# Two layers on one core: where the memory's keys of head 0 are projected

## The chip, the cores and the metric

The kernel runs on one core of one Trainium2 chip. The metric is device time in microseconds (us) of one execution; less is better. In what follows PE is TensorE (matmuls; its weight loads are listed as PEld), DVE is VectorE, ACT is ScalarE, POOL is GpSimd, and SP is the engine that issues most DMAs.

## The reference, cut to what matters

Two transformer layers on 512 tokens of width 1024. The first has three parts, token mixers, attention to a memory of 256 tokens, and a gated feed-forward network. The change touches the start of the first part and the memory's keys in the second.

```
def rms_norm(x, g):
    xf = x.astype(jnp.float32)
    y = xf * lax.rsqrt(jnp.mean(xf * xf, axis=-1, keepdims=True) + NORM_EPS) * g.astype(jnp.float32)
...
        n = rms_norm(h, norm_mix[l])
        h = h + token_mixers(n, positions, w_in[l], ...)
        n = rms_norm(h, norm_mem[l])
        mem_n = rms_norm(mem, norm_mem_kv[l])
        h = h + memory_cross_attention(n, mem_n, w_mem_q[l], w_mem_kv[l], w_mem_o[l])
...
def memory_cross_attention(n, mem_n, w_q, w_kv, w_o):
    q = (n @ w_q).reshape(B, S, MEM_HEADS, MEM_HEAD_DIM)
    k, v = jnp.split(mem_n @ w_kv, 2, axis=-1)
    k = k.reshape(B, M, MEM_HEADS, MEM_HEAD_DIM)
    ...
    s = jnp.einsum('bshd,bmhd->bhsm', q, k).astype(jnp.float32) * (MEM_HEAD_DIM ** -0.5)
```

A norm is a gain per channel and a scale per token. The scale of a memory token can be applied before the projection of its key or after it.

## The kernel before

Activations lie with channels on the 128 partitions: x is 8 chunks of 128 channels by 512 tokens (`hT`), the memory 8 chunks of 128 by 256 (`memx`). Every projection is done as three matmuls for each 128x128 block: weight and input are each split into a rounded part and the rest (`wH`, `wL`; `nH`, `nL`), and high times high, high times low and low times high are added up (`three`, L589 to L591). Of an input the high part is a copy made by ACT (`high`, L1295), the low part a subtraction on DVE (`low`, L1720).

**The weight stream.** Nearly all weights come as one stream of slots of 512 KB in the order of the table `STREAM`. SP loads slot n into one of four places of `ring`, POOL splits it into `wH` and `wL` (`split`: a one-column `tick` L540, the high part L541, the low part L543), PE multiplies. There are two pairs `wH`, `wL`; slots 2 and 3 of the program alone go into a pair of their own (`earlyH`, `earlyL`). From slot 4 on, POOL waits before it splits slot n until n-1 slots have been multiplied, whatever place the slot goes to:

```
split(r, n + 1, RAW * n + r + 1, RAW * n + r - SPL + 1, wH[:, r % SPL, :], wL[:, r % SPL, :])
```

The fourth argument is the count of multiplied slots that is waited for: for slot 4 it is 3.

**The start.** SP loads x in four pieces of 512 KB (L509), then slot 0, waits until the last piece of x has landed, and loads slots 1 to 3 (L514). ACT squares x's chunks into `mix_sq` (L1481) and DVE the last one (L2134); DVE adds them in pairs (`mix_pair`, L2128) and prepares five small tables (`lower_bounds`, L1806 to L1810). PE sums over channels with each 128x128 piece of `mix_sq` as the weights and one column of ones (L964). ACT and DVE make one over the root (`ocol`), PE spreads it over the partitions (L970), and then come, for each of 8 chunks, DVE's scaled chunk (L2141), ACT's `nH` and DVE's `nL`. The stage "head0" follows: its first two slots are multiplied together, chunk by chunk as these come (`project_two`), the next two one after the other (j2 and j3), and then the recurrence of four heads with the projections of the later heads beside it.

**The memory stage, "mem0".** While "mix_out" is projected, DVE and ACT make the normed memory `mnH`, `mnL`. "mem0" then has eight steps: j0 and j1 project two chunks of keys of head 0 (128x256 outputs, copied to `mk`), j2 and j3 two chunks of values, j4 and j6 two chunks of queries (128x512), j5 and j7 turn the values. After j1 PE also sums the squares of h for the queries' scale (`norm_sum`), which DVE inverts into `rstd` (L1741).

Of the kernel before, what the change touches and what calls it, by code (L numbers as in the profile page):

```python
# [76 lines left out]
MIX = [1, 1, 1, 0] * (DC // 2)  # L77
MEM_HEAD = [1, 1, 1, 1, 1, 0, 1, 0]
HEAD = [1, 1, 1, 1, 0]
STREAM = [  # L80
    ("head0", HEAD), ("head1", HEAD), ("head2", HEAD), ("head3", HEAD), ("q_a", [1] * 4),
    ("q_turn", [0] * 2), ("k_a", [1]), ("q_turn2", [0] * 2), ("g_first", [1]), ("v_a", [1, 0]),
    ("k_turn", [0]), ("g_rest", [1] * 3),
    ("rec_mix", MIX), ("att_mix", MIX), ("mix_out", [1] * DC),
    ("mem0", MEM_HEAD), ("mem1", MEM_HEAD), ("mem2", MEM_HEAD), ("mem3", MEM_HEAD), ("mem_o", [1] * DC),
    ("up", [1] * (2 * FC)), ("down", [3] * DC),
# [151 lines left out]
def build(nc, stream, xT, memT, pos, vecs, ident_d, const_r, const_a, const_d, sink_d, relb_d, gvec, x1_d, out_d):  # L238
    with ExitStack() as ctx:
# [56 lines left out]
        cR = place("cR", [P, COLS_R], F32R)  # L296
        top[0] += 4 * (2 * LQ - S - P)
        qT = place("qT", [P, HG_HEADS, S])
# [33 lines left out]
        earlyH = place("earlyH", [P, RAW - SPL, BLK * P], F32R, at=early0)  # L332
        earlyL = place("earlyL", [P, RAW - SPL, BLK * P], F32R, at=early0 + 4 * (RAW - SPL) * BLK * P)
        posi = place("posi", [P, RUN], I32, at=sq0)
        ang = place("ang", [P, RUN], at=sq0 + 4 * RUN)
# [119 lines left out]
        def c_d(name, a, b):  # L455
# [50 lines left out]
        @block.sync  # L506
        def _(sp):
            for c in range(0, DC, 2):
                sp.dma_start(hT[:, c:c + 2, :], xT[:, c:c + 2, :]).then_inc(ld_x[c // 2], 16)  # L509
            slots = stream.rearrange("(n r) p m -> n r p m", r=RAW)  # L510
            for r in range(RAW):
                if r == 1:
                    sp.wait_ge(ld_x[-1], 16)
                sp.dma_start(ring[:, r, :], slots[0, r]).then_inc(landed[r], 16)  # L514
            with sp.Fori(0, FULL - 1) as n:
                for r in range(RAW):
                    sp.wait_ge(split_done, RAW * n + r + 1)
# [39 lines left out]
        def _(pe):  # L557
# [400 lines left out]


            pe.wait_ge(ones_set, 2)  # L960
            for p in range(DC // 2):
                pe.wait_ge(mix_added, p + 1)
                for i in range(ST):
                    last = mm(bank(7)[:, i:i + 1], mix_sq[:, 2 * p, P * i:P * i + P], ones[:, 0:1],  # L964
                              start=p + i == 0, stop=p == DC // 2 - 1 and i == ST - 1)
            last.then_inc(sum_done, 1)
            pe.wait_ge(ld_id, 16)
            pe.wait_ge(r_made, 1)
            for i in range(ST):
# [64 lines left out]
            def mem_step(h, j):  # L1034
                stage, k0 = f"mem{h}", TURNED[f"mem{h}"]
                if j in (5, 7):
                    c = (j - 5) // 2
                    turn_chunk(stage, 2 + c, j, k0 + c, 2)
                elif j < 4:
                    project(stage, j, 1, mn_parts, MEM)  # L1040
                else:
                    project(stage, j, 1, n_parts, inputs="mem" if h == 0 and j == 4 else None)

            pe.wait_ge(nl_made, SPLIT["memory"] + DC)
            for j in range(8):
                mem_step(0, j)
                if j == 1:
                    norm_sum("mem")
# [7 lines left out]
            def mem_terms(h, i, keys):  # L1056
                if i == 0:
                    for j in (6, 7):
                        out_of_bank(pe, FIRST[f"mem{h}"] + j)
                return [(mq[:, 2 * h + b, P * i:P * i + P], mk[:, 2 * h + b, :]) for b in range(2)]  # L1060

# [168 lines left out]
        def _(act):  # L1230
# [258 lines left out]
            act.dma_start(posi[:, :], pos).then_inc(ld_pos, 16)  # L1489
            highs("mix", nH, DC)  # L1490
            for j in range(3):
# [43 lines left out]
            def mem_out(h, j):  # L1535
                stage, k0, c = f"mem{h}", TURNED[f"mem{h}"], 2 * h + j % 2
                if j < 2:
                    copy_out(stage, j, mk[:, c, :], lambda b: b[:, :MEM])
                elif j < 4:
                    raw_out(stage, j, k0 + j - 2, MEM)  # L1540
                elif j in (5, 7):
                    c = 2 * h + (j - 5) // 2
                    turned_out(stage, j, k0 + (j - 5) // 2, mv[:, :, P * c:P * c + P], MEM)

            mem_out(0, 0)
            deviation("mem")
            for j in (1, 2, 3, 5, 7):
                mem_out(0, j)
# [141 lines left out]
        def _(dve):  # L1690
# [505 lines left out]
            def mem_query(h, b):  # L2196
                bk, free = product(f"mem{h}", 4 + 2 * b)
                V.tensor_tensor(mq[:, 2 * h + b, :], bk, rstd[:, :], ALU.mult).then_inc(free, 1)
# [290 lines left out]
def weight_stream(a):  # L2489
# [45 lines left out]
    for h in range(HG_HEADS):  # L2535
        cs = slice(P * h, P * h + P)
        parts[f"head{h}"] = np.concatenate([blocks(w[:, cs]) for w in (fz_f, fz_b, q_r, i_r)], 0)
    for h in range(MEM_HEADS):
        cs = slice(256 * h, 256 * h + 256)
        parts[f"mem{h}"] = np.concatenate([blocks(w[:, cs]) for w in (mem_k, mem_v, a["w_mem_q"][0])], 0)  # L2540
    out = [parts[name] for name, need in STREAM if sum(need)]
# [51 lines left out]
```

## Time and profile before

| | |
|---|---|
| timed runs | 1502.7 us median of 3 (1501.58 to 1502.85) |
| span of the profiled execution, first to last instruction | 1500.9 us |
| busy: PE, PEld | 1454.4 us, 1147.4 us |
| busy: DVE, POOL, ACT | 934.2 us, 832.0 us, 453.0 us |
| first matmul of head0 | at 20.77 us |
| start of head0's third slot (j2) | at 34.90 us |
| first matmul of mem0 | at 493.80 us |

The profile has no time of its own for the profiled execution beside its span; the median of the timed runs is 1.8 us above that span. PE is busy for 97% of the span, but a busy PE is not one at its peak: a matmul counts as busy until its modelled end, so one reads the distance from one start to the next. Times in the rows below are microseconds from the start of the span.

### The profile page before, as it was taken

Reading aid. Unit: us, or ns where it says so; the run is one execution under the profiler, and the core shown is the slowest. Engines: PE = TensorE matmul, PEld = TensorE weight load, DVE = VectorE, ACT = ScalarE, POOL = GpSimd, SP = SyncE. Lnnn points to the kernel's source line nnn. Section 1 sums busy time; section 2 is a strip of 40 time slices with the busy share of each in tenths; the row PEclk is TensorE's granted clock in tenths of the full one; section 3 lists DMA queues with packets and bytes.
Section 4 is the critical chain, followed back from the end, with each engine's and each line's share of the span. In section 5 each row is a group of like instructions: output and inputs, shape, how many; then the busy total and the mean of one; then the engine's idle time right before and its main releaser. Section 6 shows DMA issues by size and latency. Waiting matters only on the chain.

```text
span 1500.9 us, 19989 instructions
## 1 busy us (share of the span) xinstructions
PE 1454.4 (97%) x6986; PEld 1147.4 (76%) x6986; DVE 934.2 (62%) x1877; ACT 453.0 (30%) x888; POOL 832.0 (55%) x675
## 2 busy tenths in 40 slices
PE   6999999999999899999999999999999999999998
PEld 5777777676788788687888888887867777667887
DVE  4557798687238431568776765233777897686146
ACT  3555442366223111321010101011343334364112
POOL 4533323433666777266767777776755434444663
PEclk9999999999999999999999999999999999999999
DMA  6121111221332333132333333334224531322331
GB/s 222 57 71 43 43 43 43 65 62 57 109 91 95 113 112 108 47 98 85 99 98 98 99 91 106 98 112 136 85 85 144 106 89 51 115 74 92 114 96 65
DMA packets 37018, 135.61 MB, mean 90 GB/s; under 512 B 4296, under 2 KB 4552, under 8 KB 36296
## 3 DMA queue, kind: packets, MB, share of 16 engines
q1 hardware_dynamic: 33264, 121.13, 26.6%
q10 hardware_dynamic: 3672, 13.35, 3.4%
q8 instruction: 56, 0.92, 0.3%
q14 instruction: 26, 0.21, 0.0%
HBM read 127.64 MB, written 6.82 MB: 90 GB/s over the span
## 4 chain that ended last, share of the span: by engine, by line
PE 83%; DVE 8%; issue 3%; ACT 2%; POOL 1%; PEld 1%; DMA 0%; PEldq 0%; ACTq 0%; SPq 0%; POOLq 0%; DVEq 0%
PE pair L589 23%; PE pair L591 22%; PE pair L590 22%; PE pair L876 3%; PE pair L904 3%; DVE X L1888 2%; PE pair L888 2%; PE pair L806 1%; POOL wL L543 1%; DVE lev L1897 1%; DVE dx L2044 1%; POOL wH L541 1%; ACT E L1343 0%; DMA hT<-xT 0%; PE pair L793 0%
## 5 line engine op out<-in xcount | busy, mean ns | idle before, releaser
L543 POOL TENSOR_TENSOR wL<-ring,wH 128x1024 fp32r<-128x1024 f32 x221 | 541.0, 2448 | 18.4
L589 PE MATMUL pair<-nH,wH 128*128 128x512 f32 x1048 | 420.3, 401 | 8.4 <-DVE nL L1720 3.3
L591 PE MATMUL pair<-nH,wL 128*128 128x512 f32 x1048 | 409.7, 391 | 0.0
L590 PE MATMUL pair<-nL,wH 128*128 128x512 f32 x1048 | 409.6, 391 | 0.0
L540 POOL TENSOR_TENSOR tick<-tick 128x1 f32<-128x1 f32 x223 | 57.2, 257 | 632.1 <-PE pair L591 622.5
L589 PEld LDWEIGHTS pair<-nH,wH 128*128 128x128 f32 x1048 | 197.3, 188 | 69.6 <-issue 19.7
L541 POOL TENSOR_SCALAR wH<-ring 128x1024 fp32r<-128x1024 f32 x221 | 235.8, 1067 | 0.0
L591 PEld LDWEIGHTS pair<-nH,wL 128*128 128x128 f32 x1048 | 197.4, 188 | 42.2
L590 PEld LDWEIGHTS pair<-nL,wH 128*128 128x128 f32 x1048 | 197.6, 189 | 40.2 <-issue 1.4
L1566 ACT ACTIVATE sgb<-cv 128x512 f32<-128x512 f32 x22 | 13.9, 634 | 209.6 <-DVE cv L2226 209.6
L589 PE MATMUL pair<-aH,wH 128*128 128x512 f32 x176 | 69.1, 393 | 0.0
L591 PE MATMUL pair<-aH,wL 128*128 128x512 f32 x176 | 68.6, 390 | 0.0
L590 PE MATMUL pair<-aL,wH 128*128 128x512 f32 x176 | 68.5, 389 | 0.0
L1729 DVE TENSOR_TENSOR sums<-sums,sq 128x512 f32<-128x512 f32 (+1 forms) x30 | 54.5, 1817 | 11.5 <-ACT sq L1263 10.8
L1888 DVE TENSOR_TENSOR X<-E,qT 128x64 f32<-128x64 f32 x192 | 35.2, 224 | 41.5 <-ACT E L1343 41.5
L2225 DVE SCALAR_TENSOR_TENSOR cv<-gpad,vec,cv 128x512 f32<-128x512 f32 x22 | 56.7, 2578 | 0.8
L1416 ACT ACTIVATE dx<-dx,stat 128x128 f32<-128x128 f32 (+3 forms) x64 | 36.0, 563 | 63.6 <-DVE stat L2050 63.3
L2252 DVE TENSOR_TENSOR hT<-pair,hT 128x512 f32<-128x512 f32 x8 | 5.5, 692 | 78.5 <-PE pair L591 78.5
L2062 DVE TENSOR_SCALAR dx<-dx,stat 128x128 f32<-128x128 f32 (+3 forms) x64 | 51.9, 811 | 2.3
L2222 DVE TENSOR_TENSOR gpad<-pair,rstd 128x512 f32<-128x512 f32 x22 | 15.2, 692 | 56.0 <-PE pair L591 56.0
L1343 ACT ACTIVATE E<-pair 128x768 f32<-128x768 f32 (+1 forms) x40 | 32.0, 852 | 42.1 <-PE pair L717 24.9
L589 PE MATMUL pair<-mnH,wH 128*128 128x256 f32 x128 | 37.4, 292 | 3.4 <-POOL wL L543 3.4
(410 smaller groups left out, 2669.8 us busy)
## 6 DMA issues: line engine op xcount, KB each, us to landing
ring<-stream SPq DMA_DIRECT2D x223, 512.0 KB, 3.6
gvec<-gv ACTq DMA_DIRECT2D x1, 2560.0 KB
hT<-xT SPq DMA_DIRECT2D x4, 512.0 KB, 5.9
x_d<-hT ACTq DMA_DIRECT2D x1, 2048.0 KB, 7.3
toep<-gvec ACTq DMA_DIRECT2D x8, 256.0 KB, 3.4
hT<-x_d ACTq DMA_DIRECT2D x1, 2048.0 KB, 7.8
out<-yo SPq DMA_DIRECT2D x4, 512.0 KB, 3.6
cD<-const_d ACTq DMA_DIRECT2D x1, 1345.0 KB, 6.1
```

The costliest lines, as they stand in the source:

```text
L540: pool.tensor_tensor(tick[:, 1:2], tick[:, 0:1], tick[:, 0:1], ALU.add).then_inc(high_done, 1)
L541: pool.tensor_scalar(high, ring[:, r, :], 1.0, 0.0, ALU.mult, ALU.add).then_inc(high_done, 1)
L543: pool.tensor_tensor(low, ring[:, r, :], high.bitcast(F32), ALU.subtract).then_inc(split_done, 1)
L589: mm(out, a[0], b[0], start=first, stop=False)
L590: mm(out, a[0], b[1], start=False, stop=False)
L591: return mm(out, a[1], b[0], start=False, stop=last)
L876: last = mm(out, *pairs[t], start=t == 0, stop=t == count - 1)
L904: last = mm(out[rows, qs], w, turned[:, j % 2, t, qs], start=n_t == 0, stop=n_t == len(kind["serves"]) - 1)
L1729: V.tensor_tensor(sums[:, :width], sums[:, :width], sq[:, a % 2, :width], ALU.add).then_inc(sq_added, 1)
L1888: last = V.tensor_tensor(two(X[:, m % 2, kind, xs])[:, half], factor(kind, d), two(src)[:, half], ALU.mult)
L2062: V.tensor_scalar(px, px, st[:, 5:6], None, ALU.mult).then_inc(a_prob, 1)
L2225: own(V.scalar_tensor_tensor(out=y, in0=x[:, 0:S], scalar=w[0], in1=y, op0=ALU.mult, op1=ALU.add))
```

## The change

A stage "keys0" of two slots stands in front of the stream: the two key chunks of head 0, taken out of "mem0" (which keeps six steps, j2 to j7). They are projected from `mem0x`, the memory as loaded, times the gain alone; the result is copied to `keys0`, and DVE multiplies it by the tokens' scale later, after the memory's norm. So the memory is loaded twice, and split a second time: ACT makes `mem0H` in 8 instructions, DVE `mem0L` in 8. SP's queue now begins with the memory (1 MB) and slots 0 and 1, and x comes behind them. PE does half of the first key chunk, x's sums, the other half, the spreading of the scale, and then the second key chunk.

```
+MEM_FROM = [2, 0, 0, 0]
...
-    ("head0", HEAD), ("head1", HEAD), ("head2", HEAD), ("head3", HEAD), ("q_a", [1] * 4),
+    ("keys0", [1] * 2), ("head0", HEAD), ("head1", HEAD), ("head2", HEAD), ("head3", HEAD), ("q_a", [1] * 4),
...
-    ("mem0", MEM_HEAD), ("mem1", MEM_HEAD), ("mem2", MEM_HEAD), ("mem3", MEM_HEAD), ("mem_o", [1] * DC),
+    ("mem0", MEM_HEAD[2:]), ("mem1", MEM_HEAD), ("mem2", MEM_HEAD), ("mem3", MEM_HEAD), ("mem_o", [1] * DC),
...
+            slots = stream.rearrange("(n r) p m -> n r p m", r=RAW)
+            sp.dma_start(mem0x[:, :, :], memT).then_inc(ld_mem0, 16)
+            for r in range(2):
+                sp.dma_start(ring[:, r, :], slots[0, r]).then_inc(landed[r], 16)
             for c in range(0, DC, 2):
                 sp.dma_start(hT[:, c:c + 2, :], xT[:, c:c + 2, :]).then_inc(ld_x[c // 2], 16)
-            slots = stream.rearrange("(n r) p m -> n r p m", r=RAW)
-            for r in range(RAW):
-                if r == 1:
-                    sp.wait_ge(ld_x[-1], 16)
+            sp.wait_ge(ld_x[-1], 16)
+            for r in range(2, RAW):
                 sp.dma_start(ring[:, r, :], slots[0, r]).then_inc(landed[r], 16)
...
+            def first_keys(c, a, b):
+                out = open_bank(FIRST["keys0"] + c)[:, :MEM]
+                if a == 0:
+                    open_slot()
+                for k in range(a, b):
+                    pe.wait_ge(m0l_made, k + 1)
+                    last = three(out, weight(n_slot[0] - 1, k), (mem0H[:, k, :], mem0L[:, k, :]), k == 0, k == DC - 1)
+                if b == DC:
+                    last.then_inc(multiplied, 1)
+
+            first_keys(0, 0, 4)
...
             last.then_inc(sum_done, 1)
+            first_keys(0, 4, DC)
...
             last.then_inc(mix_wide, 1)
+            first_keys(1, 0, DC)
             project_two("head0", n_parts, "mix")
...
-            for j in range(8):
+            for j in range(MEM_FROM[0], 8):
                 mem_step(0, j)
-                if j == 1:
+                if j == 3:
                     norm_sum("mem")
...
+            act.wait_ge(ld_vec, 16)
+            act.wait_ge(ld_mem0, 16)
+            for c in range(DC):
+                A(mem0H[:, c, :], mem0x[:, c, :], ACT.Copy, scale=vcol("norm_mem_kv", c)).then_inc(m0h_made, 1)
...
-            highs("mix", nH, DC)
+            copy_out("keys0", 0, keys0[:, 0, :], lambda b: b[:, :MEM])
+            highs("mix", nH, 1)
+            copy_out("keys0", 1, keys0[:, 1, :], lambda b: b[:, :MEM])
+            for c in range(1, DC):
+                high("mix", c, nH[:, c, :])
...
             bound_differences()
+            for c in range(DC):
+                dve.wait_ge(m0h_made, c + 1)
+                V.scalar_tensor_tensor(out=mem0L[:, c, :], in0=mem0x[:, c, :], scalar=vcol("norm_mem_kv", c),
+                                       in1=mem0H[:, c, :].bitcast(F32), op0=ALU.mult, op1=ALU.subtract).then_inc(m0l_made, 1)
             mix_pair(0)
...
+            for c in range(2):
+                V.tensor_tensor(keys0[:, c, :], keys0[:, c, :], scale_of("memory")[:, :MEM], ALU.mult).then_inc(keys0_scaled, 1)
```

Three places show the new order (the lines of the changed kernel have other numbers). On SP, at the start of the program, before:

```order
L509 DMA hT<-xT 128x1024 x4
L514 DMA ring<-stream 128x1024
L514 DMA ring<-stream 128x1024 [waits ld_input3]
L514 DMA ring<-stream 128x1024 x2
L515 UNCONDITIONAL_BRANCH
```

and now:

```order
L514 DMA mem0x<-memT 128x2048
L516 DMA ring<-stream 128x1024 x2
L518 DMA hT<-xT 128x1024 x4
L521 DMA ring<-stream 128x1024 [waits ld_input3]
L521 DMA ring<-stream 128x1024
L522 UNCONDITIONAL_BRANCH
```

x now stands behind 2 MB, and two slots instead of three wait for its last piece (`ld_input3`).

On DVE, from its first instruction to x's scaled chunks (`lbs` are the small tables, `mix_sq` x's squares), before:

```order
L1802 TENSOR_TENSOR lbs<-vec,lbs 128x2x4
L2128 TENSOR_TENSOR mix_sq<-mix_sq 128x512
L1806 TENSOR_TENSOR lbs<-lbs 128x8
L1807 RECIPROCAL lbs<-lbs 128x8
L1808 TENSOR_TENSOR lbs<-lbs 128x8
L1809 TENSOR_SCALAR lbs<-lbs 128x8
L1810 TENSOR_SCALAR lbs<-lbs 128x8
L2134 TENSOR_TENSOR mix_sq<-hT 128x512
L2128 TENSOR_TENSOR mix_sq<-mix_sq 128x512 x3
L2138 RECIPROCAL ocol<-ocol 128x4
```

and now:

```order
L1834 TENSOR_TENSOR lbs<-vec,lbs 128x2x4
L2165 SCALAR_TENSOR_TENSOR mem0L<-mem0x,vec,mem0H 128x256 x8
L2160 TENSOR_TENSOR mix_sq<-mix_sq 128x512
L1838 TENSOR_TENSOR lbs<-lbs 128x8
L1839 RECIPROCAL lbs<-lbs 128x8
L1840 TENSOR_TENSOR lbs<-lbs 128x8
L1841 TENSOR_SCALAR lbs<-lbs 128x8
L1842 TENSOR_SCALAR lbs<-lbs 128x8
L2170 TENSOR_TENSOR mix_sq<-hT 128x512
L2160 TENSOR_TENSOR mix_sq<-mix_sq 128x512 x3
L2174 RECIPROCAL ocol<-ocol 128x4
```

Eight instructions with both tensor inputs in SBUF stand ahead of everything that x's norm needs from DVE.

On ACT, from the root of x's sums to head0's outputs (`kk`), before:

```order
L1484 ACTIVATE ocol<-pair 128x4
L1485 ACT_TABLE_LOAD
L1485 ACTIVATE warm<-ones 128x1
L1486 DMA landing<-const_r 128x1408
L1487 DMA cA<-const_a 128x2176
L1488 DMA sinks<-sink 128x8
L1489 DMA posi<-pos 128x32
L1295 ACTIVATE nH<-pair 128x512 x8
L1314 ACTIVATE kk<-pair 128x512 x2
```

and now (the name with a number is the compiler's for `keys0`):

```order
L1512 ACTIVATE ocol<-pair 128x4
L1513 ACT_TABLE_LOAD
L1513 ACTIVATE warm<-ones 128x1
L1514 DMA landing<-const_r 128x1408
L1515 DMA cA<-const_a 128x2176
L1516 DMA sinks<-sink 128x8
L1517 DMA posi<-pos 128x32
L1275 ACTIVATE keys_106<-pair 128x256
L1319 ACTIVATE nH<-pair 128x512
L1275 ACTIVATE keys_106<-pair 128x256
L1319 ACTIVATE nH<-pair 128x512 x7
L1338 ACTIVATE kk<-pair 128x512 x2
```

The copy of the second key chunk stands between x's first and second `nH`.

## Rows read from the trace of the kernel before

**Rows 1.** The page, section 4: the chain that ended last, by engine.

```profile
PE 83%; DVE 8%; issue 3%; ACT 2%; POOL 1%; PEld 1%; DMA 0%; PEldq 0%; ACTq 0%; SPq 0%; POOLq 0%; DVEq 0%
```

**Rows 2.** Timeline of the start: start, duration, engine, line, operation [idle before, releaser].

```profile
9.32 0.69 DVE L2134 TENSOR_TENSOR mix_sq<-hT 128x512 f32<-128x512 f32 x1 [1.36 <-DMA hT<-xT]
...
10.61 0.67 POOL L540 TENSOR_TENSOR tick<-tick 128x1 f32<-128x1 f32 x1 [9.62 <-DMA ring<-stream]
10.67 5.28 PE L964 MATMUL pair<-ones,mix_sq 128*128 128x1 f32 x24 [1.66 <-DVE mix_sq L2128]
...
16.52 2.05 PE L970 MATMUL pair<-ident,ocol 128*128 128x128 f32 x8 [0.57 <-DVE ocol L2138]
...
20.77 0.80 PE L589 MATMUL pair<-nH,wH 128*128 128x512 f32 x1 [2.20 <-DVE nL L1720]
...
34.90 0.50 PE L589 MATMUL pair<-nH,earlyH 128*128 128x512 f32 x1
```

**Rows 3.** Busy by stretch; the last three columns: granted clock, DMA share, GB/s.

```profile
20.00:22.00 2.00, 1.23 (x3) 0.84 (x3) 1.96 (x4) 1.06 (x2) 2.00 (x1) 1.00 1.03 433
```

**Rows 4.** Instructions on the tile ring from 0 to 30 us: issue to landing.

```profile
DMA to landing us min/median/max: 3.6/4.5/7.6
```

**Rows 5.** Timeline of DVE and POOL at the same moments, later in the kernel.

```profile
709.43 1.06 POOL L541 TENSOR_SCALAR wH<-ring 128x1024 fp32r<-128x1024 f32 x1
...
710.18 0.85 DVE L2235 TENSOR_TENSOR pair<-fu,gpad 128x512 f32<-128x512 f32 x1
...
710.58 2.71 POOL L543 TENSOR_TENSOR wL<-ring,wH 128x1024 fp32r<-128x1024 f32 x1
...
992.54 2.40 POOL L543 TENSOR_TENSOR wL<-ring,wH 128x1024 fp32r<-128x1024 f32 x1
...
992.63 2.87 DVE L2254 SCALAR_TENSOR_TENSOR uL<-hT,g,uH 128x512 fp32r<-128x512 f32 x1 [0.79 <-ACT uH L1574]
```

**Rows 6.** Timeline of PE: its pace around 27 us, and L702 much later.

```profile
26.16 0.63 PE L589 MATMUL pair<-nH,wH 128*128 128x512 f32 x1
...
27.22 0.39 PE L589 MATMUL pair<-nH,wH 128*128 128x512 f32 x1
27.45 0.39 PE L590 MATMUL pair<-nL,wH 128*128 128x512 f32 x1
...
258.79 2.73 PE L702 MATMUL pair<-ones,kk 128*128 128x1 f32 x24
```

**Rows 7.** Timeline: one nL, one nH, and a 256-column copy.

```profile
22.80 0.68 DVE L1720 TENSOR_TENSOR nL<-pair,nH 128x512 fp32r<-128x512 f32 x1
22.92 0.60 ACT L1295 ACTIVATE nH<-pair 128x512 fp32r<-128x512 f32 x1 [0.79 <-DVE pair L2141]
...
496.87 0.38 ACT L1251 ACTIVATE mk<-pair 128x256 f32<-128x256 f32 x1 [0.68 <-PE pair L591]
```

**Rows 8.** Timeline of POOL: the first and last instruction of slot 4's split.

```profile
40.72 0.20 POOL L540 TENSOR_TENSOR tick<-tick 128x1 f32<-128x1 f32 x1 [14.73 <-PE pair L591]
...
42.01 3.04 POOL L543 TENSOR_TENSOR wL<-ring,wH 128x1024 fp32r<-128x1024 f32 x1
```

**Rows 9.** Timeline of PE in mem0: j0's first and fourth matmul, then the first of j1, j2 and j4.

```profile
493.80 0.28 PE L589 MATMUL pair<-mnH,wH 128*128 128x256 f32 x1
...
494.15 0.28 PE L589 MATMUL pair<-mnH,wH 128*128 128x256 f32 x1
...
497.94 0.36 PE L589 MATMUL pair<-mnH,wH 128*128 128x256 f32 x1 [1.11 <-POOL wL L543]
...
502.33 0.36 PE L589 MATMUL pair<-mnH,wH 128*128 128x256 f32 x1 [0.42 <-POOL wL L543]
...
509.58 0.47 PE L589 MATMUL pair<-nH,wH 128*128 128x512 f32 x1 [0.51 <-issue]
```

**Rows 10.** Timeline of DVE in mem0: the last nL, and rstd.

```profile
499.86 0.68 DVE L1720 TENSOR_TENSOR nL<-pair,nH 128x512 fp32r<-128x512 f32 x1
...
502.64 3.35 DVE L1741 RECIPROCAL rstd<-std 128x512 f32<-128x512 f32 x1 [1.82 <-ACT std L1270]
```

More of the change, by code:

```diff
@@ L296, in build @@
         cR = place("cR", [P, COLS_R], F32R)
-        top[0] += 4 * (2 * LQ - S - P)
         qT = place("qT", [P, HG_HEADS, S])
@@ L333, in build @@
         earlyL = place("earlyL", [P, RAW - SPL, BLK * P], F32R, at=early0 + 4 * (RAW - SPL) * BLK * P)
+        keys0 = place("keys0", [P, 2, MEM], at=1775 * 128)
+        mem0x = place("mem0x", [P, DC, MEM], at=qa0)
+        mem0H = place("mem0H", [P, DC, MEM], F32R, at=qa0 - 4 * 4 * S)
+        mem0L = place("mem0L", [P, DC, MEM], F32R, at=gla0)
         posi = place("posi", [P, RUN], I32, at=sq0)
@@ L467, in build @@
         scale_out = sem("scale_out")
+        ld_mem0, m0h_made, m0l_made, keys0_scaled = (sem(n) for n in ("ld_mem0", "m0h_made", "m0l_made", "keys0_scaled"))
         ones_set, borders, angles, waves, spreads, widened, tables, lb_diff, lb_exp = (
@@ L1034, in mem_step @@
             def mem_step(h, j):
-                stage, k0 = f"mem{h}", TURNED[f"mem{h}"]
+                stage, k0, a = f"mem{h}", TURNED[f"mem{h}"], MEM_FROM[h]
                 if j in (5, 7):
                     c = (j - 5) // 2
-                    turn_chunk(stage, 2 + c, j, k0 + c, 2)
+                    turn_chunk(stage, 2 + c - a, j - a, k0 + c, 2)
                 elif j < 4:
-                    project(stage, j, 1, mn_parts, MEM)
+                    project(stage, j - a, 1, mn_parts, MEM)
                 else:
-                    project(stage, j, 1, n_parts, inputs="mem" if h == 0 and j == 4 else None)
+                    project(stage, j - a, 1, n_parts, inputs="mem" if h == 0 and j == 4 else None)
             pe.wait_ge(nl_made, SPLIT["memory"] + DC)
-            for j in range(8):
+            for j in range(MEM_FROM[0], 8):
                 mem_step(0, j)
-                if j == 1:
+                if j == 3:
                     norm_sum("mem")
@@ L1057, in mem_terms @@
                 if i == 0:
+                    if h == 0:
+                        pe.wait_ge(keys0_scaled, 2)
                     for j in (6, 7):
-                        out_of_bank(pe, FIRST[f"mem{h}"] + j)
-                return [(mq[:, 2 * h + b, P * i:P * i + P], mk[:, 2 * h + b, :]) for b in range(2)]
+                        out_of_bank(pe, FIRST[f"mem{h}"] + j - MEM_FROM[h])
+                return [(mq[:, 2 * h + b, P * i:P * i + P], mk[:, 2 * h + b, :] if h else keys0[:, b, :]) for b in range(2)]
             def mem_value(h, t, bk):
@@ L1535, in mem_out @@
             def mem_out(h, j):
-                stage, k0, c = f"mem{h}", TURNED[f"mem{h}"], 2 * h + j % 2
+                stage, k0, c, a = f"mem{h}", TURNED[f"mem{h}"], 2 * h + j % 2, MEM_FROM[h]
                 if j < 2:
@@ L1539, in mem_out @@
                 elif j < 4:
-                    raw_out(stage, j, k0 + j - 2, MEM)
+                    raw_out(stage, j - a, k0 + j - 2, MEM)
                 elif j in (5, 7):
                     c = 2 * h + (j - 5) // 2
-                    turned_out(stage, j, k0 + (j - 5) // 2, mv[:, :, P * c:P * c + P], MEM)
-            mem_out(0, 0)
+                    turned_out(stage, j - a, k0 + (j - 5) // 2, mv[:, :, P * c:P * c + P], MEM)
+            mem_out(0, 2)
             deviation("mem")
-            for j in (1, 2, 3, 5, 7):
+            for j in (3, 5, 7):
                 mem_out(0, j)
@@ L2196, in mem_query @@
             def mem_query(h, b):
-                bk, free = product(f"mem{h}", 4 + 2 * b)
+                bk, free = product(f"mem{h}", 4 + 2 * b - MEM_FROM[h])
                 V.tensor_tensor(mq[:, 2 * h + b, :], bk, rstd[:, :], ALU.mult).then_inc(free, 1)
@@ L2537, in weight_stream @@
         parts[f"head{h}"] = np.concatenate([blocks(w[:, cs]) for w in (fz_f, fz_b, q_r, i_r)], 0)
+    parts["keys0"] = blocks(mem_k[:, :256])
     for h in range(MEM_HEADS):
         cs = slice(256 * h, 256 * h + 256)
-        parts[f"mem{h}"] = np.concatenate([blocks(w[:, cs]) for w in (mem_k, mem_v, a["w_mem_q"][0])], 0)
+        parts[f"mem{h}"] = np.concatenate([blocks(w[:, cs]) for w in (mem_k, mem_v, a["w_mem_q"][0])], 0)[MEM_FROM[h]:]
     out = [parts[name] for name, need in STREAM if sum(need)]
```

## The prediction

> **What bounds the kernel now.** I read the chain that ended last first: PE makes up 83% of it [rows 1], so time moves when PE is made to start later or wait longer, or has less to do in a stage that it bounds. The change touches two stages, which I read apart. At the start PE waits for x's norm: the last piece of x has landed at 9.32, x's sums occupy PE from 10.67 to 15.95, the spreading of the scale ends at 18.57, head0 begins at 20.77 and its third slot, j2, at 34.90 [rows 2]. In mem0 the reader is to see that POOL sets the pace: j1 and j2 wait for wL, and from j0 to j4 it takes 509.58 - 493.80 = 15.78 us [rows 9], though the four 256-column slots need 4 x 24 matmuls of 0.117 us (three from 493.80 to 494.15), 11.2 us.
>
> **What the change takes away: 7.25 us in mem0.** Its first two slots go. j2 takes j0's place at 493.80, j3 that of j1 at 497.94, and j4 is the third slot and starts when POOL has split it, as j2 did, at 502.33: 509.58 - 502.33 = 7.25 us earlier [rows 9]. The two steps were also cover. What j4 and the query need next is in time: the last nL is done at 500.54, before 502.33, and rstd at 505.99, before j4's 24 matmuls of 0.23 us end at 507.8 [rows 6, 10]. If that cover failed, the bound would be PE's own work, 48 x 0.117 = 5.6 us. The two multiplications of keys0 by the tokens' scale (256 columns, about the 0.38 us of a 256-column copy [rows 7]) lie on DVE ahead of the residuals of mix_out, where each chunk of PE's work lasts 24 x 0.23 = 5.5 us, and cost nothing; without that cover, 0.8 us.
>
> **What it adds at the start, step by step.**
>
> *Bytes.* 2 MB now stand ahead of x, and DMA moves 433 GB/s [rows 3]: 2.1 / 0.433 = 4.85 us. The last piece lands at 14.2 instead of 9.3. Slot 0 has 1 MB less ahead of it: 10.6 - 2.4 = 8.2; slot 1 at 9.4. Slots 2 and 3 are issued at 14.2 and land 3.6 to 4.5 us later, slot 2 about 18.2, slot 3 about 19.4 [rows 2, 4].
>
> *DVE against POOL.* In the kernel before, POOL's first split begins at 10.6, when DVE has nearly finished x's squares [rows 2]. Now four splits run while DVE makes mem0L, the pair sums and the tables. What that costs is in two places of the trace. POOL's L543 runs from 992.54 to 994.94; DVE's L2254, the same operation as mem0L, begins at 992.63 and lasts until 995.50, so it does its 0.56 us of work when POOL has ended. At 709.43 the two alternate: POOL's L541 ends at 710.49, DVE's L2235 then takes until 711.03, and POOL's L543, 2.71 us instead of 2.40, starts behind it [rows 5]. I read it as a strict exclusion, one instruction each in turn, for DVE instructions with two SBUF inputs. The Trainium skill's page "SBUF — State Buffer", section "Who interferes with whom", says so as a rule: such an instruction contends with a GpSimd instruction that reads SBUF, and whoever is first has the shared ports for its whole length. It speaks against this change, and the rows agree; without it the sum below would be that of the first rival.
>
> So in turn, with POOL's 0.2, 1.05 and 2.4 us a slot, DVE's 0.3 us for 256 columns and 0.55 for 512: mem0L's first chunks from about 7.3; slot 0's low part 9.9 to 12.3, slot 1's 14.3 to 16.7, with one or two chunks let in between the instructions; the last of mem0L at 17.0, the first pair 17.7, tables until slot 2 is there at 18.2; its high part until 19.5, DVE's square of x's last chunk until 20.05, its low part until 22.45, the second pair 23.0, third 23.65, slot 3's high part 24.7, the fourth pair 25.3. One more turn lost among the tables makes it 27.9. In the kernel before, the fourth pair was ready at 11.8. PE takes 0.22 us a matmul of these sums (5.28 / 24), eight for a pair: sums end at 28.3 to 29.7, against 15.95. I take 29.0.
>
> *Keys on PE.* PE's first 12 key matmuls and the first pair's sums are done by then. TensorE's clock column reads 1.00 [rows 3], yet a 512-column matmul at 26.16 takes 0.63 us and at 27.22 takes 0.39: the array ran at the 1.2 GHz level until 26.6, after 5.8 us of projection, and the sums ahead of it had not raised it (0.22 us each; 2.73 / 24 = 0.114 late in the kernel) [rows 6]. Keys of 256 columns then cost about 0.22 each. The second half of chunk 0 stands between the sums and the spreading: 12 x 0.22 = 2.6, to 31.6; spreading 2.05, to 33.7; chunk 1, 24 matmuls: 5.3 at the lower level throughout, 3.4 if the clock rises 5.8 us after 29.0 (5 at 0.22, 19 at 0.12). Keys end at T = 37.1 to 39.0; I take 37.7.
>
> *x's chunks behind the keys.* ACT's copy of key chunk 1 stands ahead of x's second nH, so that nL of chunk 1 comes at T + 0.38 + 0.60 + 0.68 and three hand-overs, T + 1.9 [rows 7]. PE does 3 of 48 matmuls before that and 45 after, at 0.23: head0's first slot ends at T + 11.4, its second at T + 12.1. The lower-clock part of the kernel before (20.77 to 26.6) has gone into the keys by then.
>
> *Slot 4.* It used to be head1's first and was split while j2 and j3 ran [rows 8]. Now it is head0's j2, and POOL waits for three multiplied slots: keys, keys, and head0's first, which ends only with the second beside it. Split: 0.2 + 1.05 + 2.4 and gaps, 3.7 us; rows 8 show 4.3 (40.72 to 45.05) with DVE in the way, as DVE's decays for head0 will be. I take 4.2: j2 starts at T + 15.6, PE idle for 3.5 us. Behind it everything follows as before: slot 5 is split while j2 runs.
>
> *Sum.* j2 at 37.7 + 15.6 = 53.3 instead of 34.90: +18.4. Recurrence and mixing hang on x's projections and shift as a whole. With -7.25: +11.1, less a little because I have taken each turn of the ports at its longest: +10.8. The span of 1500.9 becomes 1511.7; the median 1502.7 lies 1.8 above that span, so 1513.5 us.
>
> **Rivals.**
>
> *The ports do not bind (no wait between DVE and POOL).* The fourth pair is ready at 14.2 + 2.5 = 16.7 as before behind x's last piece; PE, with the keys' first half from 12.4 and one pair's sums, begins the other three at 16.8 and ends at 22.1; T = 22.1 + 2.6 + 2.05 + 5.3 = 32.0 or 30.1; j2 at 45.7 to 47.6, +10.8 to +12.7, net +3.5 to +5.5. This is also where the kernel can come out faster: by its clock. Break-even is j2 at 34.90 + 7.25 = 42.15, T = 26.5. With the array at 2.4 GHz from the first keys on, sums cost 0.114, keys 0.12 and spreading half: the pairs then set the sums' end at 17.8, T = 17.8 + 1.4 + 1.0 + 2.9 = 23.1, j2 at 38.7, net -3.4: 1499.3. Between them, the clock up 5.8 us after the first key, T is 25.6 and the net -1. Page "TensorE: Matmul & The Clock Gate", section "What's actually happening", of the Trainium skill states that activity lifts the clock, which is the case for this. Against it: 7 us of sums and spreading left the clock down before [rows 2, 6], and the rows on the ports are plain.
>
> *More turns lost.* If DVE gets one instruction per POOL slot's low part, tables and squares included, the pairs come some 3 us later still and T is about 41.5: j2 +22, net +15, 1518.
>
> *mem0 gives less.* If the query's wait for rstd replaces POOL's, 5.6 instead of 7.25: 1515.
>
> **How the numbers follow.** Ports bind as summed 0.62; ports free 0.22 (net at or below -3: 0.08, within 3 us: 0.06, slower: 0.08); more turns 0.11; less in mem0 0.05. 0.2%, 3 us, is about what measurement can tell. Faster 0.08, same 0.07, slower 0.85. The likeliest is 1513.5, its own bounds 1509 (the first turns missed, clock up early) to 1517. The range reaches down to the slow end of free ports, 1506, and up to more turns, 1519.
>
> **What would show it.** x's last piece at 14.2; mem0L taking more than 1 us on average; DVE's square and pairs ending near 25; PE's sums near 29; keys' end near 37.7; an idle PE of 3 us or more ahead of j2, released by POOL; j4 in mem0 8.5 us after mem0's first matmul. If the pairs end before 18, the ports are refuted and the first rival stands; if j2 starts before 42.15, the sign is wrong; if PE's later waits take up part of the shift, the sum is too large though each step holds.

## The result, and the profile after

The changed kernel takes 1509.4 us, the median of four runs (1507.3 to 1513.0), against 1502.7 for the kernel before on the same chip: a ratio of 1.005, with a 95% interval from 1.0038 to 1.0063. It is slower by 0.5%. The profiled execution is one of 1510.5 us; its span is 1508.5 us, 7.6 more than that of before.

In the chain that ended last PE and DVE have one point less than in [rows 1], and issue, POOL and DMA one more each. The page of the changed kernel, sections 1 and 4:

```profile
PE 1456.2 (97%) x6986; PEld 1149.3 (76%) x6986; DVE 950.5 (63%) x1887; ACT 456.0 (30%) x896; POOL 833.8 (55%) x675
...
PE 82%; DVE 7%; issue 4%; ACT 2%; POOL 2%; PEld 1%; DMA 1%; PEldq 0%; SPq 0%; ACTq 0%; POOLq 0%; DVEq 0%
```

The start, which answers to [rows 2], on SP, POOL and DVE in the timeline of the changed kernel (start, duration, engine, line, operation, and in brackets the idle time before and what ended it):

```profile
13.92 0.81 SPq L521 DMA_DIRECT2D ring<-stream  x2
...
7.69 0.45 POOL L547 TENSOR_TENSOR tick<-tick 128x1 f32<-128x1 f32 x1 [6.71 <-DMA ring<-stream]
...
17.58 0.61 POOL L547 TENSOR_TENSOR tick<-tick 128x1 f32<-128x1 f32 x1 [1.65 <-DMA ring<-stream]
18.15 1.49 POOL L548 TENSOR_SCALAR earlyH<-ring 128x1024 fp32r<-128x1024 f32 x1
19.73 2.65 POOL L550 TENSOR_TENSOR earlyL<-ring,earlyH 128x1024 fp32r<-128x1024 f32 x1
...
6.82 6.90 DVE L2165 SCALAR_TENSOR_TENSOR mem0L<-mem0x,vec,mem0H 128x256 fp32r<-128x256 f32 x8
13.64 2.85 DVE L2160 TENSOR_TENSOR mix_sq<-mix_sq 128x512 f32<-128x512 f32 x1
...
17.45 0.69 DVE L2170 TENSOR_TENSOR mix_sq<-hT 128x512 f32<-128x512 f32 x1
18.05 4.87 DVE L2160 TENSOR_TENSOR mix_sq<-mix_sq 128x512 f32<-128x512 f32 x3
```

SP issues slots 2 and 3 at 13.92, when x has landed. Eight chunks of `mem0L` take 6.90 us; the first pair sum, which takes 0.68 us in the kernel with POOL held back (below), takes 2.85, and the other three end only at 18.05 + 4.87 = 22.9. Beside them POOL's instructions are long too: 1.49 us at 18.15 for a high part that takes 1.06 in [rows 5].

PE in the same stretch, from the last of x's sums to j2 and beyond:

```profile
22.98 1.87 PE L984 MATMUL pair<-ones,mix_sq 128*128 128x1 f32 x8 [0.61 <-DVE mix_sq L2160]
24.71 0.56 PE L596 MATMUL pair<-mem0H,wH 128*128 128x256 f32 x1
...
27.42 1.31 PE L991 MATMUL pair<-ident,ocol 128*128 128x128 f32 x8
28.49 0.36 PE L596 MATMUL pair<-mem0H,wH 128*128 128x256 f32 x1
...
31.32 0.28 PE L598 MATMUL pair<-mem0H,wL 128*128 128x256 f32 x1
32.12 0.47 PE L596 MATMUL pair<-nH,earlyH 128*128 128x512 f32 x1 [0.52 <-issue]
...
43.43 0.39 PE L598 MATMUL pair<-nH,earlyL 128*128 128x512 f32 x1
47.04 0.47 PE L596 MATMUL pair<-nH,wH 128*128 128x512 f32 x1 [3.21 <-POOL wL L550]
...
48.50 0.63 PE L596 MATMUL pair<-nH,wH 128*128 128x512 f32 x1
48.93 0.63 PE L597 MATMUL pair<-nL,wH 128*128 128x512 f32 x1
...
51.89 0.40 PE L598 MATMUL pair<-nH,wL 128*128 128x512 f32 x1
```

The keys end at T = 31.6, head0's first two slots at 43.8. Then PE stands idle for 3.21 us, and what ends that is POOL's low part of slot 4: j2 begins at 47.04 instead of 34.90, 12.1 us later. One line has no place in the prediction, the one at 48.50: a matmul takes 0.63 us again and they begin 0.43 apart instead of 0.23, until 51.9.

POOL's side of that wait:

```profile
43.23 0.20 POOL L547 TENSOR_TENSOR tick<-tick 128x1 f32<-128x1 f32 x1 [16.79 <-PE pair L598]
...
44.51 2.38 POOL L550 TENSOR_TENSOR wL<-ring,wH 128x1024 fp32r<-128x1024 f32 x1
```

POOL was idle for 16.79 us and waited for a multiplied slot, not for a transfer.

The clock by stretch (busy time of PE, PEld, DVE, ACT and POOL with counts, then granted clock, DMA share, GB/s):

```profile
44.00:48.00 4.00, 0.96 (x4) 0.86 (x5) 3.93 (x3) 0.46 (x1) 3.92 (x4) 1.00 0.00 0
48.00:52.00 4.00, 4.00 (x12) 3.15 (x11) 0.78 (x1) 0.00 (x0) 2.92 (x2) 0.57 0.45 131
...
224.00:236.00 12.00, 9.97 (x27) 5.06 (x26) 11.76 (x41) 4.17 (x6) 0.00 (x0) 0.72 0.16 44
```

The stretch behind the idle time is granted 0.57 on the mean: most of it at 1.2 GHz. (The column also reads 1.00 from 12 to 48 us, although key matmuls begin 0.21 us apart until 27.2 and 0.12 apart from 28.7 on; why it can't be used there is said at the end.) A second stretch of that kind, near 230 us, has its like in the kernel before, later and shorter:

```profile
260.00:268.00 8.00, 7.31 (x27) 3.94 (x27) 3.16 (x13) 1.27 (x3) 2.65 (x2) 0.79 0.21 66
```

mem0 in the changed kernel, which answers to [rows 9], on PE:

```profile
508.72 0.28 PE L596 MATMUL pair<-mnH,wH 128*128 128x256 f32 x1
...
512.86 0.35 PE L596 MATMUL pair<-mnH,wH 128*128 128x256 f32 x1 [1.11 <-POOL wL L550]
...
517.19 0.47 PE L596 MATMUL pair<-nH,wH 128*128 128x512 f32 x1 [0.36 <-issue]
```

From mem0's first matmul to j4 it is now 8.47 us instead of 15.78, so 7.31 are saved there; that first matmul itself comes at 508.72 instead of 493.80, 14.92 later. The difference, 7.6, is the difference of the spans. Behind mem0, and between the start and mem0 but for the clock, nothing moves.

### The profile page after: what moved, and what is told of

It is laid out like the page before. It is cut to its first block, busy times and chain, and to the rows that moved or that the text cites. A ratio compares the mean times of both kernels' runs of the same rounds, so it can differ in the third digit from the quotient of the medians.

```text
span 1508.5 us, 20010 instructions
## 1 busy us (share of the span) xinstructions
PE 1456.2 (97%) x6986; PEld 1149.3 (76%) x6986; DVE 950.5 (63%) x1887; ACT 456.0 (30%) x896; POOL 833.8 (55%) x675
## 3 DMA queue, kind: packets, MB, share of 16 engines
HBM read 128.69 MB, written 6.82 MB: 90 GB/s over the span
## 4 chain that ended last, share of the span: by engine, by line
PE 82%; DVE 7%; issue 4%; ACT 2%; POOL 2%; PEld 1%; DMA 1%; PEldq 0%; SPq 0%; ACTq 0%; POOLq 0%; DVEq 0%
PE pair L596 23%; PE pair L598 22%; PE pair L597 22%; PE pair L883 3%; PE pair L911 3%; DVE X L1920 2%; PE pair L895 2%; PE pair L813 1%; POOL wL L550 1%; DVE lev L1929 1%; DMA hT<-xT 1%; DVE dx L2076 1%; POOL wH L548 0%; ACT E L1367 0%; PE pair L800 0%
## 5 line engine op out<-in xcount | busy, mean ns | idle before, releaser
L550 POOL TENSOR_TENSOR wL<-ring,wH 128x1024 fp32r<-128x1024 f32 x221 | 541.5, 2450 | 18.4
L1367 ACT ACTIVATE E<-pair 128x768 f32<-128x768 f32 (+1 forms) x40 | 32.0, 852 | 42.8 <-PE pair L724 24.9
L596 PEld LDWEIGHTS pair<-aH,wH 128*128 128x128 f32 x176 | 33.0, 188 | 8.6 <-issue 1.9
```

What stands on the lines that cost most here:

```text
L550: pool.tensor_tensor(low, ring[:, r, :], high.bitcast(F32), ALU.subtract).then_inc(split_done, 1)
L596: mm(out, a[0], b[0], start=first, stop=False)
```

## The experiments

The theory: three things make the start longer, each by an amount of its own. DVE and POOL exclude each other while `mem0L` and the pair sums are made; slot 4 is split late because its wait counts slots; and the bytes, the splits and the keys themselves take time. mem0 gives back 7.3. The rivals: the late norm is only a matter of bytes; the half clock, not the ports, is what makes the first 30 us long; slot 4 is late for its transfer. Every kernel was timed in five rounds against the kernel before on the same chip, and ratios are given with their 95% intervals. The kernel before took 1501.8 to 1502.2 us in these rounds, not 1502.7, so differences below are taken against its own median in the same rounds; the whole change is +6.7 us by that measure.

**One part of the change alone: mem0 without keys, and no keys at the start.** The kernel before, with "mem0" cut to six steps; the keys of head 0 are left out, and the first two chunks of the normed memory are used in their place.

```
-    ("mem0", MEM_HEAD), ...
+    ("mem0", MEM_HEAD[2:]), ...
...
+                return [(..., mk[:, 2 * h + b, :] if h else mnH[:, b, :].bitcast(F32)) for b in range(2)]
```

> The kernel before with only the second half of the change: the key chunks of head 0 are not projected at all (the normed memory's first two chunks stand in for them), nothing is added at the start. Theory: POOL sets the pace of mem0, so j4 starts 8.5 us behind mem0's first matmul instead of 15.8, and the time is 7.25 us less, 1495.4. Rival 1: PE's own work is what is saved, 5.6 us, 1497.1. Rival 2: the two steps covered the queries' norm, and a wait for it takes their place; under 4 us, above 1498.7.

Measured: 1495.1 us, ratio 0.9955 (0.9942 to 0.9969), 6.8 us less. In its trace j4 begins 500.81 - 492.33 = 8.48 us after mem0's first matmul, as in the changed kernel. The time alone does not decide, since its interval, 4.7 to 8.7 us, holds the 5.6 of the first rival too; the trace does: 7.30 us less in mem0, which is the gain forecast at POOL's pace, and not 5.6.

**The other part alone: the new start, and mem0 whole.** The keys of head 0 are then projected twice.

```
-MEM_FROM = [2, 0, 0, 0]
+MEM_FROM = [0, 0, 0, 0]
...
-    ("mem0", MEM_HEAD[2:]), ...
+    ("mem0", MEM_HEAD), ...
```

> The changed kernel with mem0 as before: the key chunks of head 0 are projected at the start and once more in mem0 (where the result is not used), so that only the new start differs from the kernel before. Theory: the start costs what the profile shows, 12 us up to j2 and 2 us of half clock behind it, and mem0's saving is simply subtracted; this kernel takes 1502 + 14 = 1516. Rival: mem0's saving is partly used up later in the changed kernel, and the start costs less than 12; 1513 or below.

Measured: 1515.9 us, ratio 1.009 (1.0075 to 1.0105), 13.7 us more. With the 6.8 of the kernel ahead: +6.9, and the whole change measured +6.7. The two halves add up; the interval of the start alone, 11.3 to 15.8 us, would hide a third part of 2 us.

**Slot 4's wait counts buffers.** POOL's first round of the loop is written out, and waits there for what really frees the pair: slots 0 and 1 for slots 4 and 5.

```
-            with pool.Fori(1, FULL) as n:
+            for r in range(RAW):
+                split(r, 2, RAW + r + 1, (1, 2, 5, 6)[r], wH[:, r % SPL, :], wL[:, r % SPL, :])
+            with pool.Fori(2, FULL) as n:
```

> The changed kernel, but POOL splits slots 4 and 5 as soon as the slots that used the same buffers (0 and 1, the keys) are multiplied, not after three and four. Theory: the idle PE ahead of j2 (43.8 to 47.0 us) and the half clock behind it (48.3 to 51.9) are the price of that wait. j2 starts near 43.8, no drop of the clock there, and the time falls by 3.2 to 5 us, to 1504.5 to 1506. Rival: PE's later waits take it up; j2 is earlier, but the time stays within 1 us of 1509.4.

Measured: 1504.3 us, ratio 1.0017 (1.0007 to 1.0026), +2.5 us instead of +6.7: 4.2 us of the loss are gone (5.1 by the bare times). Slot 4 is split from 27.7 to 31.4, and what POOL waits for ahead of it is PE, not a transfer: the rival of a late transfer falls. POOL's first instruction for slot 4 in this kernel, PE at j2, and the clock behind it:

```profile
27.73 0.19 POOL L547 TENSOR_TENSOR tick<-tick 128x1 f32<-128x1 f32 x1 [1.34 <-PE pair L600]
...
43.99 0.50 PE L598 MATMUL pair<-nH,wH 128*128 128x512 f32 x1
```

```profile
44.00:52.00 8.00, 8.00 (x35) 6.64 (x36) 3.39 (x6) 2.81 (x4) 2.04 (x3) 1.00 0.00 1
```

No idle time stands ahead of j2 any more, and the granted clock is 1.00 throughout. In the traced execution of the changed kernel the idle 3.2 us had cost that much and some 1.6 behind it (eight matmuls, 0.196 us more each). That second part does not always follow such a wait, as a kernel below shows.

**Slot 1's split behind the pair sums.** POOL keeps off DVE until x's sums are made.

```
                 for r in range(RAW):
+                    if r == 1:
+                        pool.wait_ge(mix_added, DC // 2)
                     split(...)
```

> The changed kernel, but POOL begins slot 1's split only when DVE has finished x's four pair sums, so that only slot 0's split meets DVE. Theory: DVE and POOL exclude each other; with POOL still, the fourth pair sum ends near 17 us instead of 22.9, PE's sums near 21.7 instead of 24.9, and the time falls by about 3 us, to 1506. Rival: the bytes ahead of x set it, and the pair sums end within 1 us of where they did; the time stays near 1509.4.

Measured: 1506.0 us (1504.5 to 1509.0), ratio 1.003 (1.0018 to 1.0042), +4.1 us instead of +6.7: 2.6 us less than the changed kernel (3.4 by the bare times). Timeline of this kernel, DVE's first pair sum and the other three, PE's sums, PE's spreading, and j2:

```profile
12.71 0.68 DVE L2162 TENSOR_TENSOR mix_sq<-mix_sq 128x512 f32<-128x512 f32 x1
...
14.97 1.89 DVE L2162 TENSOR_TENSOR mix_sq<-mix_sq 128x512 f32<-128x512 f32 x3
...
14.50 6.82 PE L986 MATMUL pair<-ones,mix_sq 128*128 128x1 f32 x32
...
23.88 1.91 PE L993 MATMUL pair<-ident,ocol 128*128 128x128 f32 x8
...
44.34 0.77 PE L598 MATMUL pair<-nH,wH 128*128 128x512 f32 x1 [3.22 <-POOL wL L550]
```

The same three pair sums take 1.89 us instead of 4.87, the spreading begins at 23.9 instead of 27.4, and j2 comes 2.7 us earlier; the idle time ahead of it stays, 3.22 us. The operations are the same and only POOL was moved out of the way, so the length of the sums was POOL's doing. But the pairs end 6.0 us earlier, at 16.9, and j2 only 2.7: PE's 32 sums, 0.21 us apart, now run without a break until 21.3, and they, not DVE, set the end. (Slot 0's split still meets `mem0L` here.)

**Both.** The two edits together.

> The changed kernel with both: POOL splits slots 4 and 5 as soon as their buffers are free, and slot 1 only after x's pair sums. Theory: the two costs lie one behind the other on one path, so their gains add up: 1509.4 less 5.1 and 3.4 gives 1501, within 1 us of the kernel before. Rival: they share a part (the drop of the clock, which both may be avoiding), and the time is that of the better one or 1 us less, 1503 to 1504.5.

Measured: 1500.4 us (1498.1 to 1501.6), ratio 0.9986 (0.9977 to 0.9995), -1.6 us: faster than the kernel before. The rival, 1503 to 1504.5, falls. The gains of the two edits alone, 4.2 and 2.6 us, would leave -0.1; with intervals of 1 to 2 us to either side of each time they may add up, as the theory has it, or do a little more. PE in this kernel:

```profile
14.65 4.05 PE L988 MATMUL pair<-ones,mix_sq 128*128 128x1 f32 x32
...
21.03 1.64 PE L995 MATMUL pair<-ident,ocol 128*128 128x128 f32 x8
...
37.92 0.50 PE L600 MATMUL pair<-nH,wH 128*128 128x512 f32 x1
```

In this trace j2 is 3.0 us later than in the kernel before, mem0 gives back 7.3, and the span is 4.5 us shorter (1496.4 against 1500.9). That is not the execution of the median: the traced one took 1498.2 us, four of the eleven took 1498.1 to 1498.6, and seven 1500.1 to 1501.6. Up to x's sums PE's program and what feeds it are those of the kernel with slot 1's split held back, but the 32 sums take 4.05 us here and 6.82 there, most of them 0.12 us apart instead of 0.21: 2.7 us of the distance between the two traces are the clock and neither edit. An estimate for the other seven is j2 at 37.9 + 2.7 = 40.6, 5.7 later than in the kernel before, which with mem0's 7.3 gives the -1.6 of the median. No trace of one of the seven was kept, so this fits and is not shown.

**All keys ahead of x's sums.** If the clock is not what counts, moving PE's second half chunk out of the way of the spreading gains its 2.7 us.

```
-            first_keys(0, 0, 4)
+            first_keys(0, 0, DC)
...
-            first_keys(0, 4, DC)
```

> The changed kernel, but all of key chunk 0 is projected ahead of x's sums, in PE's idle time from 14.8 us. Theory: the second half of the chunk stood on the path between the sums and the spreading of the scale (24.7 to 27.4 us); the spreading starts near 25 instead of 27.4 and the time falls by about 2.3 us, to 1507. Rival: these matmuls are what brought the clock up at 28 us; without them the last 24 key matmuls run at the lower level (5.3 instead of 2.9 us) and the time stays at 1509.4.

Measured: 1508.5 us, ratio 1.0046 (1.0033 to 1.006), +6.7 us: no change that can be told from the changed kernel. The spreading comes 2.0 us earlier, at 25.42, but x's first matmul only 0.35 earlier. PE in this kernel:

```profile
25.42 2.05 PE L990 MATMUL pair<-ident,ocol 128*128 128x128 f32 x8 [0.57 <-DVE ocol L2173]
27.12 0.56 PE L596 MATMUL pair<-mem0H,wH 128*128 128x256 f32 x1
27.48 0.41 PE L597 MATMUL pair<-mem0L,wH 128*128 128x256 f32 x1
...
31.77 0.47 PE L596 MATMUL pair<-nH,earlyH 128*128 128x512 f32 x1 [0.52 <-issue]
```

Key matmuls of 0.41 us, 0.21 apart, run until 29.4; in the changed kernel they are 0.12 apart from 28.7 on. From the spreading to the first key it took 1.7 us instead of 1.1, and the second key chunk 4.1 instead of 3.1; so the gain was given back at the lower clock, with sums of one column and a wait where the second half chunk had been. The rival has the time right and the size wrong: it put these keys at 5.3.

**Matmuls with nothing to do ahead of the keys.** Seven products of ones, 128x512, at PE's start, in the changed kernel and in the kernel before.

```
+            pe.wait_ge(ones_set, 2)
+            for _ in range(7):
+                mm(bank(5).rearrange(...), ones[:, :], ones[:, None, :].broadcast_to([P, 4, P]), start=True, stop=True)
```

> The changed kernel, with seven 128x512 matmuls of ones on PE from 1 us on, into a bank that nothing reads then. Theory: they bring the array to 2.4 GHz before the first key; sums and first keys then take half as long, but DVE's pair sums still end near 22.9 us, so that only some 2 us are gained: the keys end near 29.3 instead of 31.6 us, the time is 1507. Rival 1: the lower clock was the main cost of the new start; 4 us or more are gained, 1505 or less. Rival 2: such matmuls do not raise the clock, as x's sums and the spreading of the scale did not; the time stays.

Measured: 1508.9 us, ratio 1.0048 (1.0035 to 1.0062), +6.9 us: no gain, a miss. The clock by stretch in this kernel:

```profile
12.00:18.00 6.00, 3.75 (x17) 3.49 (x18) 5.83 (x10) 4.16 (x7) 4.30 (x5) 0.54 0.65 218
18.00:24.00 6.00, 5.05 (x24) 4.88 (x24) 5.28 (x4) 0.00 (x0) 5.92 (x5) 0.50 0.55 208
```

Behind the products PE waits 2.65 us for the first split, and the clock is down by 12 to 18 us. From 18 to 24 PE counts as busy for 5.05 of 6 us, with x's sums of one column, and is granted 0.50. So this kernel had the lower clock in x's sums as well, and does not tell what the full clock would be worth there. Later in this trace j2 is waited for as in the changed kernel, but what comes behind it runs at the full clock:

```profile
47.95 0.47 PE L596 MATMUL pair<-nH,wH 128*128 128x512 f32 x1 [3.22 <-POOL wL L550]
...
48.00:52.00 4.00, 4.00 (x18) 3.33 (x19) 1.66 (x2) 0.00 (x0) 3.85 (x3) 1.00 0.43 131
```

> The kernel before with the same seven matmuls ahead of x's sums. Theory: sums end near 13 us instead of 16, head0's first two slots run at full clock but for slot 1's split, which ends at 18.7; j2 starts near 28.7 instead of 34.9, the time falls by about 6 us, to 1496.5. Rival: the matmuls do not raise the clock, or it has fallen again before 13 us; under 2 us.

Measured: 1500.1 us, ratio 0.9991 (0.9982 to 1.0), 1.9 us less where 6 were expected, and hardly to be told from no gain: the rival is right. PE's sums in this kernel:

```profile
9.80 3.91 PE L967 MATMUL pair<-ones,mix_sq 128*128 128x1 f32 x32
```

Directly behind the products the sums gain, 0.12 us apart, but the clock is down again from 13.1 to 23.3, in the spreading and in head0's first chunks.

**The best version.** Both edits, slot 1 loaded behind x, and the products of ones; and the same without the products.

```
-            for r in range(2):
-                sp.dma_start(ring[:, r, :], slots[0, r]).then_inc(landed[r], 16)
+            sp.dma_start(ring[:, 0, :], slots[0, 0]).then_inc(landed[0], 16)
...
-            for r in range(2, RAW):
+            for r in range(1, RAW):
```

> The changed kernel with all of it: slots 4 and 5 split early, slot 1 loaded behind x and split after x's pair sums, and the seven matmuls ahead. Theory: sums end near 18 us, slot 1's split at 20.5, keys at 23.4, j2 starts near 36, one us later than in the kernel before, and mem0 gives 7.3 us: about 1496.3, which beats the kernel before and lies within 1 us of it with the warm-up. Rival: the bytes and the splits ahead of head0 bind at the full clock as well; j2 near 40 and 1500.

Measured: 1499.6 us (1497.7 to 1500.7), ratio 0.9981 (0.9972 to 0.999): the fastest of all, but not told apart from the two edits alone (their intervals overlap). It is 3.3 us above its forecast and near the rival's 1500. j2 and the clock in this kernel:

```profile
39.30 0.50 PE L599 MATMUL pair<-nH,wH 128*128 128x512 f32 x1
...
18.00:24.00 6.00, 6.00 (x30) 6.00 (x29) 0.18 (x1) 2.04 (x4) 5.83 (x5) 0.50 0.78 285
```

j2 came at 39.3, not near 36. The full clock that theory and rival both took for granted was lost from 18 to 24 us, so the rival's reason is not tested by this run.

> The kernel with slots 4 and 5 split early and slot 1 split after x's pair sums, and now slot 1 also loaded behind x, so that x has 1.5 instead of 2 MB ahead of it. Theory: DVE's low parts of the memory and its tables end at 14.5 us, after x has landed (13.9), so that x's landing 1.2 us earlier gives nothing: within 0.5 us of 1500.4. Rival: the bytes ahead of x bind; 1.2 us less.

Measured: 1500.7 us, ratio 0.9991 (0.9982 to 1.0), -1.5 us: slot 1's place in the queue gains nothing over the two edits. DVE in this kernel shows why:

```profile
6.62 6.12 DVE L2168 SCALAR_TENSOR_TENSOR mem0L<-mem0x,vec,mem0H 128x256 fp32r<-128x256 f32 x8
...
14.31 0.69 DVE L2173 TENSOR_TENSOR mix_sq<-hT 128x512 f32<-128x512 f32 x1
```

`mem0L` holds DVE until 12.7, and the first pair and the tables until 14.3. With POOL out of the way DVE's own work ahead of x's square, not x's last piece, sets where the sums begin.

## Why the prediction was right, and which term was too large

The direction and the mechanisms held, and the time fell in the range. The forecast was 4.1 us too high at its centre. That it was no further off is in part luck: j2 came 6.3 us earlier than forecast, and 2.8 us that the sum did not have were lost behind it.

**Right.** mem0's 7.25 us measured 7.31, at POOL's pace (and 6.8 of device time by itself). The bytes: slots 2 and 3 issued at 13.92 for 14.2, slot 0's split at 7.69 for 8.2, slot 2's at 17.58 for 18.2. The keys' half chunk ahead of the spreading took 2.7 for 2.6. The second slot's end came at T + 12.2 for T + 12.1. Slot 4: PE idle for 3.21 us for 3.5, released by POOL, and its cause was shown by the edit that removes it. Nothing of the shift was taken up later.

**The step that was mis-sized** is the one that begins "So in turn", on DVE against POOL, with what PE does behind it: the fourth pair was put at 25.3, PE's sums at 29.0 and T at 37.7. Measured: 22.9, 24.9 and 31.6. The exclusion is there (1.89 us against 4.87 for the same three sums without POOL and beside it), but DVE lost fewer turns than the sum gave it. Timeline of the changed kernel, the third and the fourth pair each by itself:

```profile
18.66 1.52 DVE L2160 TENSOR_TENSOR mix_sq<-mix_sq 128x512 f32<-128x512 f32 x1
...
20.10 2.83 DVE L2160 TENSOR_TENSOR mix_sq<-mix_sq 128x512 f32<-128x512 f32 x1
```

The third pair waits out slot 2's high part (18.15 to 19.64) and the fourth its low part (19.73 to 22.38). In the forecast the second pair waited out that low part and the fourth slot 3's high part besides. What made the difference is that the last of `mem0L` was done at 13.6, not 17.0, and the first pair at 16.5; POOL then waited for slot 2 until 17.58, and the tables, x's square and the second pair got through ahead of the high part. That is 2.4 us. The sums then ended 1.9 us behind the last pair and not 3.7, since PE had kept up with the pairs: 1.7 more. And the clock, forecast to rise 5.8 us after 29.0, rose in the spreading near 28, so that spreading and second key chunk took 1.1 and 3.1 us instead of 2.05 and 4: 1.9 more. Together 6.0 of the 6.1 us by which T was too late, and j2's +18.4 became +12.1.

How much of it reaches the time was mis-sized as well. Against the first rival the sum gave the ports 5.7 to 7.6 us at j2 (53.3 against 45.7 to 47.6); with POOL held back from slot 1 on, j2 came 2.7 us earlier. And the side that waits can be POOL: in the kernel before, DVE's three pairs take 1.89 us (9.94 to 11.83) although POOL's first split begins at 10.61, and it is POOL's tick and high part that are long, 0.67 and 1.49 us instead of 0.20 and 1.05 for the next slot. Timeline of the kernel before, beside POOL's tick at 10.61 in [rows 2]:

```profile
9.94 1.89 DVE L2128 TENSOR_TENSOR mix_sq<-mix_sq 128x512 f32<-128x512 f32 x3
...
11.24 1.49 POOL L541 TENSOR_SCALAR wH<-ring 128x1024 fp32r<-128x1024 f32 x1
```

On the ports, the rule of the Trainium skill's page "SBUF — State Buffer", section "Who interferes with whom", that was weighed in the prediction agrees with these runs: DVE's sums with two SBUF inputs take 2.6 times as long beside POOL's splits as without them. By the first rival j2 was to come at 45.7 to 47.6; it came at 47.04, inside that range. So that number alone would not have told the theory from the first rival; the rows of the pairs, 22.9 against 16.7 (16.9 with POOL held back), and the kernel with POOL held back do. The rival had the keys' chunk and its spreading at the lower clock, and the two errors met.

**What the sum did not have** is the clock after the start. From j2's +12.1 and mem0's -7.3 the span would be 4.8 longer; it was 7.6. The stretch at 1.2 GHz behind j2's idle time is 1.6 us of that. The stretch near 230 us is enough for the other 1.2: 0.28 of 12 us lost, 3.4, against 0.21 of 8 us, 1.7, in the kernel before. Whether the change moves that second stretch, or only the run, stays open: the changed kernel's four runs, 1507.3, 1508.2, 1510.5 and 1513.0, go with mean clocks of 0.998, 0.998, 0.996 and 0.995, while the kernel with slot 4's wait mended lies within 1.2 us. No run here set it apart.

**The balance.** The new start costs 13.7 us. Mending slot 4's wait alone takes 4.2 of them away, keeping POOL off the pair sums 2.6, both together 8.3. The other 5.4 lie in what is left when both are mended, the work of `mem0L` on DVE, the keys on PE, their clock and the copies. The runs do not set these apart; they show only that slot 1's place in the queue is not it. No kernel kept the full clock through the whole start; the rival that blames the half clock is neither shown nor refuted for these 5.4 us, and the 2.7 us in x's sums, above, are the one figure for it.

## What to carry to other kernels

Work that is put into an engine's idle time at the start is paid by its neighbours: here a quarter of the keys' matmuls fitted PE's wait for x, and the rest, with what they needed from POOL, DVE and the queue of slots, cost about twice what was saved (13.7 us against 6.8). When a slot is put in front of a stream, look at every wait that counts slots where it should count free buffers, and at which engine splits or copies for it while another engine makes what everyone waits for. Two edits of a line or a few turned a loss of 0.5% into a gain of 0.14%; the idea was sound, its place between its neighbours was not.

## What was not expected of the hardware

In the changed kernel a wait of 3.2 us on PE was followed by 3.4 us at 1.2 GHz (granted 0.57 from 48 to 52), and the kernel without the wait had neither: there the stall cost half as much again as its length. It is no fixed price. Of the five traced executions that wait 3.2 us ahead of j2, four show such a stretch at j2, and the one of the changed kernel with the products of ones is granted 1.00 behind the same wait. What decides is open.

Matmuls of one column, though they filled 5.05 of 6 us of PE's time, ran with the clock granted at 0.50 in that kernel. Yet the same sums ran for the most part at the full clock, 0.12 us apart, directly behind the products of ones in the kernel before, and in the two traced executions of the two edits together, with slot 1 ahead of x and behind it, without any products. So the clock in the first 30 us differs between executions and between small changes, and a gain there should not be read from one trace.

In the changed kernel the clock column reads 1.00 at the start although the keys' matmuls lie 0.21 us apart there and 0.12 later. In these traces the column shows the clock only from the first change on that the trace holds; ahead of it, the distance of two starts tells the level.
